# A mixer in another order, its light projections in tiles of one K tile by both column halves

### Which function is being tuned?

```python
xn = rms_norm(h, g_mix_pre[i])
proj = xn @ w_in[i]
q, k, v, o, gi, gf, u = jnp.split(proj, SPLITS, axis=-1)      # q, k, v, o, u: 1024 columns each
qk = jax.nn.silu(causal_depthwise_conv(jnp.concatenate([q, k], axis=-1), w_qk_conv[i]))
...
cell = mlstm_chunkwise(q, k, v, log_i, log_f)                 # 8 heads of 128
cell = rms_norm(cell, g_mlstm[i].reshape(H, Dh))
h_ml = (jax.nn.sigmoid(o).reshape(B, S, H, Dh) * cell).reshape(B, S, MLSTM_WIDTH)
h_pool = multiscale_pool(u, w_pool[i], pool_scale[i])         # windows 2, 4, 8, 16; then 4 products of 256 x 256
mix = jnp.concatenate([h_ml, h_pool], axis=-1) @ w_out[i]
h = h + rms_norm(mix, g_mix_post[i])
...                                                           # MLP of 8192, then a gated embedding
```

### Which lines change?

o becomes 16 units of one K tile and all 1024 columns, and so do q, u and v; the two column halves go into the two halves of the partitions, so nothing has to be added, and one turn of a bank by four transpositions takes the place of two turns by products with `comb`. o's units stand among k's first eight (`k0`, steps 2 to 5), six of u's behind the last of these, q's sixteen among `k1` 0 to 3, six of u's among `k1` 4 to 6, and u's last four behind. The pooling is one bank instead of two. Of the pooled half of the output projection eight units stand ahead of the `x` units and eight behind v, among the cell's normalisation, where some matmuls on idle data stood. Slots and banks are assigned anew. The diff, cut to its core (bank numbers follow `MIX_BANKS` and `GATE_BANKS` in the MLP and the gate):

```diff
-OWN_BANK = {"o0": 3, "o1": 3, "q0": 2, "q1": 1, "u0": 0, "p0": 0, "u1": 3, "p1": 3}
-HALO_BANK = {"q0": 0, "q1": 3}
-SCORE_BANK = 2
-K0_OWN = {3: [("o0", 0), ("o0", 1)], 4: [("o0", 2), ("o0", 3)], 5: [("o0", 4), ("o0", 5)], 6: [("o0", 6), ("o0", 7)]}
-OWN_STEPS = {"o1": (0, (4, 4)), "q0": (2, (4, 4)), "q1": (4, (4, 4)), "u0": (6, (4, 4))}
-OUTP_FIRST, OUTP_MID = (0, 1, 2, 3), (8, 9, 10, 11, 4, 5)
-OUTP_LAST = dict(zip(range(2, 8), (6, 7, 12, 13, 14, 15)))
-
-
-def own_units(step):
-
-    out = []
-    for name, (first, counts) in OWN_STEPS.items():
-        if first <= step < first + len(counts):
-            at = sum(counts[:step - first])
-            out += [(name, at + j) for j in range(counts[step - first])]
-    return out
+OWN = ("o", "q", "u", "p")
+OWN_BANK = {"o": 3, "q": 1, "u": 3, "p": 0}
+HALO_BANK = 2
+SCORE_BANKS = (1, 2)
+DEN_BANK = 1
+MIX_BANKS = (3, 0)
+GATE_BANKS = (1, 2)
+LIGHT = {("k0", 2): ("o", 2), ("k0", 3): ("o", 4), ("k0", 4): ("o", 4), ("k0", 5): ("o", 6), ("k0", 7): ("u", 6),
+         ("k1", 0): ("q", 4), ("k1", 1): ("q", 4), ("k1", 2): ("q", 4), ("k1", 3): ("q", 4),
+         ("k1", 4): ("u", 2), ("k1", 5): ("u", 2), ("k1", 6): ("u", 2)}
+
+
+def light_units(step):
+
+    name, count = LIGHT.get(step, ("", 0))
+    first = sum(n for at, (other, n) in LIGHT.items() if other == name and at < step)
+    return [(name, first + i) for i in range(count)]
 
 
 UNIT_ORDER = []
+for _b in range(2):
+    for _i in range(8):
+        UNIT_ORDER += [(f"k{_b}", _i)] + light_units((f"k{_b}", _i))
+U_LATE = sum(_n for _name, _n in LIGHT.values() if _name == "u")
+UNIT_ORDER += [("u", _j) for _j in range(U_LATE, KT)] + [("pool", 0), ("pool", 1)] + [("outp", _j) for _j in range(8)]
 for _i in range(8):
-    UNIT_ORDER += [("k0", _i)] + K0_OWN.get(_i, [])
-for _i in range(8):
-    UNIT_ORDER += [("k1", _i)] + own_units(_i)
-UNIT_ORDER += [("u1", _j) for _j in range(4)] + [("pool", 0)]
-UNIT_ORDER += [("u1", _j) for _j in range(4, 8)] + [("outp", _j) for _j in OUTP_FIRST] + [("pool", 1)]
-UNIT_ORDER += [("outp", _j) for _j in OUTP_MID]
-for _i in range(8):
-    if _i in OUTP_LAST:
-        UNIT_ORDER += [("outp", OUTP_LAST[_i])]
-    UNIT_ORDER += [("x", _i)] + ([("v0", _i - 1), ("v1", _i - 1)] if _i else [])
-UNIT_ORDER += [("v0", 7), ("v1", 7)]
+    UNIT_ORDER += [("x", _i)] + ([("v", 2 * _i - 2), ("v", 2 * _i - 1)] if _i else [])
+UNIT_ORDER += [("v", 14), ("v", 15)] + [("outp", _j) for _j in range(8, 16)]
...
-SHORT = {"e": UNIT["k1", 5], "l": UNIT["outh", 3], "h": UNIT["outh", 3], "o": UNIT["outh", 15], "b": UNIT["outh", 15],
-         "f": UNIT["k1", 1], "a": UNIT["k1", 0], "d": UNIT["k0", 7], "s": UNIT["outp", 1],
-         "z": UNIT["x", 0] - 1}
+SHORT = {"e": UNIT["k1", 7], "l": UNIT["outh", 3], "h": UNIT["outh", 3], "o": UNIT["outh", 15], "b": UNIT["outh", 15],
+         "f": UNIT["k1", 0], "a": UNIT["k0", 7], "d": UNIT["k0", 7], "s": UNIT["u", 15], "z": UNIT["x", 0] - 1}
 X_OWN = U_FF + 26
 SLOT_KIND = [k for k, n in SLOTS.items() for _ in range(n)]
 SLOT_AT = {k: SLOT_KIND.index(k) for k in SLOTS}
 W_LAST = [max(_u for _i, _u in enumerate(SPLIT_UNITS) if _i % WS == _s) for _s in range(WS)]
-FREE = {"raw": 0, "e": UNIT["k0", 3], "g": UNIT["u1", 7] + 1, "k": UNIT["outp", OUTP_MID[0]],
-        "n": UNIT["x", 1], "x": XX_END, "l": UNIT["k1", 0] + 1, "p": UNIT["x", 7] + 1, "y": UNIT["v1", 7] + 1, "m": UNIT["pool", 1], "c": UNIT["x", 1] + 1,
-        "h": XX_END, "o": UNIT["q1", 7] + 1, "b": XX_END, "t": 0, "r": UNIT["k1", 7] + 3, "f": UNIT["k0", 3], "a": UNIT["o0", 1] + 1, "d": UNIT["k0", 3]}
+FREE = {"raw": 0, "e": UNIT["k0", 3], "g": UNIT["u", 15] + 1, "k": UNIT["x", 0],
+        "n": UNIT["x", 1], "x": XX_END, "l": UNIT["u", 0], "p": UNIT["x", 7] + 1, "y": UNIT["v", 15] + 1, "m": UNIT["outp", 7],
+        "c": UNIT["x", 1] + 1, "h": UNIT["k1", 6] + 1, "o": UNIT["q", 15] + 1, "b": XX_END, "t": 0, "r": UNIT["u", 14],
+        "f": UNIT["k0", 3], "a": UNIT["k0", 3] + 1, "d": UNIT["k0", 3]}
...
-                if j == 0:
-                    pe.wait_ge(pl_ready, 2 * TT)
                 for k in range(2):
                     if j:
                         pe.wait_ge(yt_v if k else yt_a, j)
                     for jt in range(TT):
+                        if j == 0 and k == 0:
+                            pe.wait_ge(pl_ready, TT + jt + 1)
...
+            def v_unit(j):
+
+                u = UNIT["v", j]
+                pe.wait_ge(yt_v if j % 2 else yt_a, j // 2 + 1)
                 pe.wait_ge(*raw_in_of(u))
-                for k, kt in enumerate(kts):
-                    mm = pe.matmul(out[T * k:T * (k + 1), :], x[:, kt, :], raw_of(u)[:, S * k:S * (k + 1)],
-                                   start=first, stop=last)
+                for i in range(NT):
+                    for half in range(2):
+                        a = T * (2 * i + half)
+                        o = S * half + P * i
+                        c = S * (2 + i // 2) + P * (i % 2)
+                        mm = pe.matmul(psA[T * half:T * (half + 1), c:c + P], yt[:, j // 2 % 2, j % 2, a:a + T],
+                                       raw_of(u)[:, o:o + P], start=j == 0 and i % 2 == 0, stop=j == KT - 1 and i % 2 == 1)
...
+            def o_unit(j):
+
+                pe.wait_ge(xo_ready, j // 2 + 1)
+                wide_unit(UNIT["o", j], bank(OWN_BANK["o"]), xo[:, j, 0:T], j == 0, j == KT - 1)
+
+            def q_unit(j):
+
+                u = UNIT["q", j]
+                out, halo = bank(OWN_BANK["q"]), bank(HALO_BANK)
+                if j == 0:
+                    pe.wait_ge(gate_done, 1)
+                    pe.wait_ge(em_ready, 1)
+                pe.wait_ge(*raw_in_of(u))
+                for half in range(2):
+                    pe.matmul(out[T * half:T * (half + 1), :], xo[:, j, 0:T], raw_of(u)[:, S * half:S * (half + 1)],
+                              start=j == 0, stop=j == KT - 1)
+                if j % 2:
+
+                    for i in range(4):
+                        mm = pe.matmul(halo[32 * i:32 * i + 16, :], xo[:, j - 1 + i // 2, T:NO],
+                                       raw_of(u - 1 + i // 2)[:, S * (i % 2):S * (i % 2 + 1)],
+                                       start=j == 1, stop=j == KT - 1)
+                    mm.then_inc(unit_done, 2)
+
+            def u_unit(j):
+
+                u = UNIT["u", j]
+                out = bank(OWN_BANK["u"])
+                if j == 0:
+                    pe.wait_ge(own_read, 1)
+                    pe.wait_ge(xg_ready, 1)
+                pe.wait_ge(*raw_in_of(u))
+                for i in range(2):
+                    for half in range(2):
+                        mm = pe.matmul(out[T * half:T * (half + 1), 256 * i:256 * (i + 1)], xg[:, 2 * half + i, j, :],
+                                       raw_of(u)[:, S * half + 256 * i:S * half + 256 * (i + 1)],
+                                       start=j == 0 and i == 0, stop=j == KT - 1 and i == 1)
+                mm.then_inc(unit_done, 1)
+
+            def turn(out, src, done):
+
+                for i in range(NT):
+                    mm = pe.transpose(out[:, P * i:P * (i + 1)], src[:, P * i:P * (i + 1)], ident[:, :])
+                mm.then_inc(done, 1)
+
+            def own_turn(name):
+
+                pe.wait_ge(ts_ready, OWN.index(name) + 1)
+                if name == "q":
+                    pe.wait_ge(ts2_ready, 1)
+                    for i in range(NT):
+                        c = 2 * (CONV - 1)
+                        pe.matmul(psB[:, S * HALO_BANK + c * i:S * HALO_BANK + c * (i + 1)], ts2[:, P * i:P * (i + 1)],
+                                  sel[:, :, :].rearrange("p b c -> p (b c)"), start=True, stop=True)
+                turn(bank(OWN_BANK[name]), ts, own_mm)
+
...
+                if i == 4:
+                    gate_sums()
+                if i == 6:
+                    own_turn("o")
+                if i == 7:
+                    gate_spread()
+                for name, j in light_units(("k0", i)):
+                    light_unit(name, j)
 
             for i in range(8):
                 window_unit("k1", i)
-                if i == 0:
-
-                    pe.wait_ge(gate_rows, 1)
-                    for t in range(TT):
-                        pe.transpose(psB[:, 2 * S + H * t:2 * S + H * (t + 1)], ga[:, P * t:P * (t + 1)], ident[0:H, 0:H])
-                    for h in range(H):
-                        mm = pe.matmul(psB[:, P * h:P * (h + 1)], nsel[:, h, :], gpair[:, :], start=True, stop=True)
-                    mm.then_inc(gate_cols, 1)
-                elif i == 2:
-                    own_turn("o1")
-                elif i == 4:
-                    own_turn("q0")
-                elif i == 6:
-                    own_turn("q1")
-                if i >= 6:
-                    scores(0, i - 6)
-                for name, j in own_units(i):
-                    own_unit(name, j)
-
-            own_unit("u1", 0)
-            own_unit("u1", 1)
-            own_turn("u0")
```

(216 more changed lines are left out.)

149 lines of the change are left out of this document (62 added, 87 removed).

### What does the profiler show before the change?

One profiled execution on the slowest core, in us unless ns is written; L12 is line 12 of the kernel. 1 busy time (PEld: TensorE's weight loads), 2 busy tenths in 40 slices (PEclk: granted clock), 3 DMA queues, 4 the chain that ended last, 5 costly groups with the idle time before them and its releaser, 6 DMA issues.

```text
span 703.1 us, 6937 instructions; the slowest of 8 cores (697.1 to 703.1 us)
## 1 busy us (share of the span) xinstructions
PE 578.6 (82%) x2980; PEld 280.3 (40%) x2980; DVE 176.2 (25%) x272; ACT 98.5 (14%) x149; POOL 4.2 (1%) x11
## 2 busy tenths in 40 slices
PE   8999999999999998999966666665666666668876
PEld 7755664667667775433311111111111111113322
DVE  7876953236546211400000000000000000001301
ACT  6722041011531112100000000000000000001101
POOL 0100000000000000000000000000000000000000
PEclk9999999999999999999999999999999999999999
DMA  8999399978999999999999999999999999999992
GB/s 233 333 332 302 115 320 339 337 234 259 330 346 321 337 338 321 339 324 335 347 344 331 336 344 347 350 337 327 341 351 344 337 333 344 349 344 339 330 346 89
DMA packets 45694, 223.33 MB, mean 318 GB/s; under 512 B 5208, under 2 KB 5464, under 8 KB 30304
## 3 DMA queue, kind: packets, MB, share of 16 engines
q1 hardware_dynamic: 45664, 222.90, 94.2%
HBM read 222.36 MB, written 0.52 MB: 317 GB/s over the span
## 4 chain that ended last, share of the span: by engine, by line
DMA 53%; PE 42%; SPq 2%; DVE 1%; ACT 1%; issue 0%; DVEq 0%; ACTq 0%
DMA raw<-pairs 13%; DMA raw_p<-pairs 10%; DMA scratch<-pairs 9%; DMA raw_x<-pairs 9%; PE psA L553 6%; PE psB L734 6%; PE psA L554 5%; PE psA L555 5%; DMA raw_k<-pairs 5%; DMA raw_t<-pairs 4%; PE psA L734 4%; DMA raw<-stream 2%; PE psA L630 2%; PE psB L663 2%; PE psB L726 2%; PE psB L654 2%
## 5 line engine op out<-in xcount | busy, mean ns | idle before, releaser
L1549 DVE SCALAR_TENSOR_TENSOR qt<-psA,rowp 128x512 f32<-128x512 f32 x8 | 5.5, 692 | 297.0 <-PE psA L749 297.0
L553 PE MATMUL psA<-xx,wh 128*128 128x512 f32 x120 | 49.2, 410 | 0.0
L554 PE MATMUL psA<-xx,wh 128*128 128x512 f32 x120 | 48.1, 401 | 0.0
L555 PE MATMUL psA<-xx,wl 128*128 128x512 f32 x120 | 48.0, 400 | 0.0
L734 PE MATMUL psB<-raw,qt 128*64 128x512 f32 x144 | 34.9, 603 | 14.6 <-DMA raw<-pairs 14.6
L1180 ACT ACTIVATE hs<-psA 128x512 f32<-128x512 f32 x8 | 4.8, 597 | 290.1 <-PE psA L734 290.1
L734 PE MATMUL psA<-raw,zf 128*64 128x512 f32 x112 | 26.9, 601 | 11.5 <-DMA raw<-pairs 11.5
L734 PE MATMUL psB<-raw_x,qt 128*64 128x512 f32 x84 | 20.3, 602 | 11.4 <-DMA raw_x<-pairs 11.4
L553 PEld LDWEIGHTS psA<-xx,wh 128*128 128x128 f32 x120 | 23.0, 191 | 13.0 <-issue 7.8
L553 PE MATMUL psA<-ph,wh 128*128 128x512 f32 x64 | 26.0, 406 | 0.0
L554 PE MATMUL psA<-pl,wh 128*128 128x512 f32 x64 | 25.3, 396 | 0.0
(11 more groups left out here) (344 smaller groups left out, 774.4 us busy)
## 6 DMA issues: line engine op xcount, KB each, us to landing
raw<-stream SPq DMA_DIRECT2D x65, 512.0 KB, 13.5
raw<-pairs SPq DMA_DIRECT2D x30, 1024.0 KB, 33.4
raw_x<-pairs SPq DMA_DIRECT2D x18, 1024.0 KB, 34.0
raw_x<-stream SPq DMA_DIRECT2D x27, 512.0 KB, 12.5
raw_g<-pairs SPq DMA_DIRECT2D x12, 1024.0 KB, 32.5
raw_p<-pairs SPq DMA_DIRECT2D x12, 1024.0 KB, 33.3
raw_w<-pairs SPq DMA_DIRECT2D x12, 1024.0 KB, 32.8
raw_k<-pairs SPq DMA_DIRECT2D x12, 1024.0 KB, 33.2
```

Source lines behind the costliest of these rows:

```text
L553: pe.matmul(out, a[0], b[0], start=first, stop=False)
L554: pe.matmul(out, a[0], b[1], start=False, stop=False)
L555: return pe.matmul(out, a[1], b[0], start=False, stop=last)
L1549: link(dve.scalar_tensor_tensor(out=r, in0=hidden_tile(c), scalar=0.0, in1=over_tiles(rowp[:, 1, :], NH), op0=ALU.max, op1=ALU.mult))
```

### How long did it take before?

| | before |
|---|---|
| time, median of 2 runs | 706.44 us (706.09 to 706.78) |
| profiled execution, its own time | 704.94 us |
| span of the slowest core in it (core 6) | 703.1 us |
| PE / PEld busy | 578.6 us (82%) / 280.3 us (40%) |
| DVE / ACT busy | 176.2 us (25%) / 98.5 us (14%) |
| moved by DMA | 223.33 MB, mean 318 GB/s |
| chain that ended last | DMA 53%, PE 42% of the span |

### What was predicted before the run?

It took the passing of the bytes through a DMA full from 300 to 680 us as the bound; -7.5 (outp behind v) - 4 (turns) + 5 (PE idle) = -6.5 us from 706.4 gave about 700 us, range 691 to 708.

### What happened to the run time?

The edit cost 1.5% of the run time.

The changed kernel takes 719.33 us (median of 11 runs) beside 708.04 us of the kernel before (10 runs). The ratio to the kernel before is 1.0147, with a 95% interval of 1.012 to 1.0173, or some 10 us slower. The prediction was 700 us, with 691 to 708.

A forecast was written before the change was run, and what follows sets the result against it.

The forecast's parts named there:

- the end is set by when the bytes have passed: From 300 to 680 us DMA is full at 340 GB/s; only its earlier idle time, 19.4 us, can be won.
- o's units used earlier only free slots: In k, light units used sooner free slots earlier, so the DMA's holes close.
- the first hole and most of the second: DMA idle time where the change acts, 8.8 + 4.6 + 6.0 = 19.4 us; these parts of it should close.
- mostly for k's own units: Where PE is full, SyncE waits for a slot, mostly for k's own units, 34.1 us.
- 22 against 8: Light units used by the end of k's first half, 22 instead of 8, so slots come free earlier.
- 44 against 36: Light units used by the end of k's second half, 44 instead of 36, so slots come free earlier.
- v ends 6.5 us earlier: v, which ended at 262.9 us, moves by -7.5 - 4 + 5 = -6.5 us.
- 4 us for the turns saved: In the mixer, four turns instead of eight, at 1.03 us or more each, save about 4 us of PE.
- 5 us for the chain from u to outp: PE idles some 5 us from u's last unit through copy, turn, pooling, turn to outp, with nothing filling it.
- my strongest way to a slower kernel: u-to-outp chain, behind VectorE's convolutions, holds PE over 15 us with all slots full; end about 712 us; no chance of its own.
- the kernel's end moves by as much as v's: At the kernel's end: it moves by v's -6.5 us, from 706.4 to about 700 us.
- the 7.5 us: Eight units of outp put behind v let v end 7.5 us earlier.

The follow-up runs named there:

- the first three experiments: Changed kernel with eight outp units among the x units (720.0, 721.5 us), with o one step later (714.0, 716.0 us), with both (711.9 us), on one chip.

### Why was the prediction wrong?

The main cause of the measured 1.5% is that six of o's units are loaded ahead of k's fifth, where the kernel before has two. With this alone taken back, by starting o's units one step of k later, the kernel took 0.9992 of the kernel before (0.9969 to 1.0014) instead of 1.0141 on the same chip; put alone into the kernel before, it made 1.0127 (1.0086 to 1.0167), of which some 4 us go with waits for VectorE that the changed kernel does not have. That the kernel did not become faster than before even so has a second cause, the eight units of outp behind v (last point below).

- **That the end is set by when the bytes have passed, and only the DMA's idle time counts: right.** In the changed kernel the DMA is full from 300 to 680 us at 340 GB/s, as before, and the 10.9 us of bytes that it is behind at 300 us is the loss (some 10 us measured).
- **That o's units used earlier only free slots: wrong, and this is the step that failed.** I counted what PE uses by the end of each half of k and never asked in which order the units come off a DMA that is already full at 20 to 40 us. Four more units ahead of k's fifth delay it by 6.2 us. ScalarE, which works in program order, waits for it (6.5 us at 37 us) before it squares the last of x, and PE waits 6.9 us for the row statistics instead of 1.4 us. What runs next is at the lower clock (four units of o in 6.45 us instead of 3.58 us). By the end of k's fifth unit PE was 8.0 us late between the slowest cores and 9.4 us on the mean of the eight, and v's end carried it on: on one chip, 262.0 us in the changed kernel against 252.8 us with o's units started later (means of the cores). The prediction had no term for this; the trace of the kernel before showed the place, since ScalarE already waited 2.45 us for that very load.
- **That the first hole and most of the second would close: half right.** The one at 60 to 80 us shrank from a missing share of 0.44 to 0.04, but that at 80 to 100 us grew from 0.23 to 0.57, and that at k's end, 0.30 at 140 to 160 us, came again as 0.39 at 160 to 180 us; in all it was 22.0 us instead of 21.2 us. A hole closed early only fills the slots sooner; what counts is when PE leaves the last full stage. Two readings behind this step were off too. SyncE did not wait mostly for k's own units: of its waits from 50 to 180 us, 102.8 us in all, 34.1 us were for PE to use k's units (52.0 us with VectorE's splitting of them) and 48.4 us for PE to use light ones. And of the light units used, 22 against 8 counts those behind k's eighth unit, 44 against 36 leaves out those behind its sixteenth; counted the first way it is 44 against 40, so the lead is half of what I had.
- **That v ends 6.5 us earlier, at 256.4 us: wrong in the changed kernel, near once the early wait is gone, and partly by luck.** In the changed kernel v ended at 264.2 us on the slowest core, and on the mean of the eight 0.7 us later than before. With o's units started one step later it ended at 257.5 us on the slowest core and 8.8 us earlier than before on the mean. Two terms were off and partly cancel. I had put 4 us for the turns saved: PE spent 2.5 us on four of them and 1.0 us on q's halo in the changed kernel, against 9.5 and 2.7 us before, 8.7 us less, since the turns that are left are shorter too (0.59 us for four transpositions, 1.03 us for eight products). And I had put 5 us for the chain from u to outp: it idled 3.5 us (0.8 + 0.7 + 2.0 us in the trace), but the four units behind it ran at the lower clock, 6.63 us instead of 3.58 us, 6.6 us together. That chain was my strongest way to a slower kernel, with more than 15 us, and it was the wrong one.
- **That the kernel's end moves by as much as v's: wrong as well.** With o's units started one step later v ended 5.4 us earlier than in the kernel before (8.8 us on the mean of the cores) and the kernel was not faster. The eight units of outp behind v are eight slots still in use, so the transfers stand when v ends (share 0.77 at 240 to 260 us with o's units later, 0.98 before the change). Five traces agree: by v's end 78.4 to 78.6 MB had been moved in the three kernels without units of outp behind v, and 74.9 to 75.6 MB in the two with eight, which is 9 to 11 us less at 340 GB/s. Moving them behind v wins 7.5 us of PE (6.9 us measured) and costs this: I took the 7.5 us as a gain and left out what they hold. With those units among the x units and nothing else altered the kernel was 1.0098 instead of 1.0141, about 3 us, with 3.2 us of idle DMA instead of 8.0 us from 230 to 262 us. With both edits, o's units later and outp's among the x units, it took 0.9857 (0.977 to 0.994) of the kernel before on another chip: the rest of the change seems to bring something, but its size is open.

The Trainium skill, "Perfetto Trace Analysis", section "Optimization Strategy" under "Identifying Performance Opportunities", says that where the most-contended engine changes over the course of a kernel one should look at the gaps within each regime and at what would let the awaited work start sooner. The traces agree with it here: the change acts in three regimes (DMA full and PE waiting until 50 us, PE full to 262 us, DMA full behind), and I had left out the first.

### What carries over to other kernels?

Where weights stream in one fixed order, moving light work forward also moves its loads ahead of someone else's. In the opening stage, while the DMA is full and nothing is buffered, each load put ahead delays all behind it by its whole transfer (here four loads, 6.2 us of transfer, and the awaited one used 7.0 us later); look for the engine that waits for one of those in program order, and at what it does next. And where all slots are full, count for each move both the time and the slots: putting work behind a point makes that point earlier, but the end follows only if the place it holds was free.

### What did the runs show of the hardware?

In the changed kernel PE waited 6.9 us on the core shown, and this cost another 4.6 us (1.7 + 2.9) after it was over, since the next matmuls ran at half the rate; so it was on all eight cores, with waits of 6.9 to 8.8 us (granted clock 0.54 to 0.64 from 44 to 56 us). With the waits of 0.5 to 1.9 us at the same place in the kernel before, three cores fell to the lower clock (0.88 granted from 38 to 52 us) and took 9.1 to 9.2 us for the statistics and k's fifth unit, and five did not (1.00) and took 7.6 to 7.7 us.

The chips differ in what their DMA moves when full: the one of the first three experiments 334 to 337 GB/s, those of all other runs 339 to 341 GB/s, in 300 to 680 us and for kernels with the same transfers. That is over 1% of this kernel's time and nearly as much as the whole effect; only ratios to the kernel before on the same chip could be used.
